# Two plain gate products made into Strassen products, and the last attention beside the first of them

**Profile.** The page is one execution under the profiler, slowest core; times in us unless marked ns, Lnnn a source line. Parts: engine busy times, 40 slices in busy tenths (PEclk is TensorE's granted clock), DMA queues, the critical chain, the costliest instruction groups (busy, mean ns, idle before and its releaser), DMA issues.

```text
span 1262.5 us, 18384 instructions
## 1 busy us (share of the span) xinstructions
PE 1249.9 (99%) x7031; PEld 1077.6 (85%) x7031; DVE 830.1 (66%) x1479; ACT 625.2 (50%) x1169; POOL 62.0 (5%) x103
## 2 busy tenths in 40 slices
PE   9999999999999999999999999999999999999998
PEld 7887777899999998887888888888878788999986
DVE  5377776697676588788565677764545525975664
ACT  5366666554445455665634333653344633453633
POOL 1000000100000000001200000000000000000000
PEclk9999999999999999999999999999999999999999
DMA  7268988168667855564515987022211122453531
GB/s 251 101 172 250 241 218 238 61 215 242 156 195 221 222 158 194 187 230 171 196 67 164 265 245 210 34 101 100 100 67 67 67 73 95 137 214 115 186 134 67
DMA packets 35224, 202.87 MB, mean 161 GB/s; under 512 B 4536, under 2 KB 5820, under 8 KB 13376
## 3 DMA queue, kind: packets, MB, share of 16 engines
q1 hardware_dynamic: 24792, 144.34, 32.0%
q0 software_dynamic: 7200, 52.43, 18.0%
q10 hardware_dynamic: 3144, 4.92, 1.3%
HBM read 193.28 MB, written 46.15 MB: 190 GB/s over the span
## 4 chain that ended last, share of the span: by engine, by line
PE 93%; DVE 3%; issue 1%; DMA 1%; ACT 1%; POOL 1%; ACTq 0%; SPq 0%; POOLq 0%; DVEq 0%
PE bank L2240 23%; PE bank L2242 23%; PE bank L2241 23%; PE sc L2240 3%; PE sc L2241 3%; PE sc L2242 3%; PE sc L2417 3%; PE tp L2426 2%; PE ob L2483 1%; PE ob L2441 1%; DVE w_lo L1410 1%; POOL rstd L692 1%; PE bank L2358 1%; PE bank L2367 1%; PE bank L2348 1%
## 5 line engine op out<-in xcount | busy, mean ns | idle before, releaser
L1410 DVE TENSOR_TENSOR w_lo<-w_raw,w_hi 128x512 fp32r<-128x512 f32 (+1 forms) x389 | 284.8, 778 | 160.8 <-ACT w_hi L820 159.9
L2240 PE MATMUL bank<-xT_hi,w_hi 128*128 128x512 f32 (+1 forms) x960 | 350.5, 365 | 1.6 <-issue 1.3
L2242 PE MATMUL bank<-xT_hi,w_lo 128*128 128x512 f32 (+1 forms) x960 | 339.1, 353 | 0.0
L2241 PE MATMUL bank<-xT_lo,w_hi 128*128 128x512 f32 (+1 forms) x960 | 338.6, 353 | 0.0
L820 ACT ACTIVATE w_hi<-w_raw 128x512 fp32r<-128x512 f32 (+1 forms) x389 | 247.8, 693 | 139.4 <-PE bank L2242 104.8
L2240 PEld LDWEIGHTS bank<-xT_hi,w_hi 128*128 128x128 f32 x960 | 181.8, 189 | 28.7 <-issue 6.4
L2242 PEld LDWEIGHTS bank<-xT_hi,w_lo 128*128 128x128 f32 x960 | 181.6, 189 | 25.5
L2241 PEld LDWEIGHTS bank<-xT_lo,w_hi 128*128 128x128 f32 x960 | 182.0, 190 | 22.5 <-issue 1.2
L2240 PE MATMUL bank<-act_hi,w_hi 128*128 128x256 f32 (+1 forms) x288 | 95.2, 331 | 0.0
L2242 PE MATMUL bank<-act_hi,w_lo 128*128 128x256 f32 (+1 forms) x288 | 95.1, 330 | 0.0
L2241 PE MATMUL bank<-act_lo,w_hi 128*128 128x256 f32 (+1 forms) x288 | 95.1, 330 | 0.0
(11 more groups left out here) (313 smaller groups left out, 2143.7 us busy)
## 6 DMA issues: line engine op xcount, KB each, us to landing
w_raw<-in_weights SPq DMA_DIRECT2D x89, 1024.0 KB, 5.0
sum_dram<-in_weights POOLq DMA_DIRECT2D x30, 1024.0 KB, 8.7
w_raw<-sum_dram SPq DMA_DIRECT2D x20, 1024.0 KB, 4.8
sum_dram<-sum_dram POOLq DMA_DIRECT2D x10, 1024.0 KB, 7.1
arena<-in_weights SPq DMA_DIRECT2D x7, 1024.0 KB, 10.4
act_f<-in_weights POOLq DMA_DIRECT2D x6, 1024.0 KB, 10.2
arena<-in_weights POOLq DMA_DIRECT2D x4, 1024.0 KB, 11.6
act_lo<-act_lo SPq DMA_DIRECT2D x24, 128.0 KB, 5.5
```

The lines of the kernel that those rows point to most:

```text
L1410: nc.vector.tensor_tensor(w_lo[SPLIT_AT[b]][:, cols], w_raw[SLOT[b]][:, cols], w_hi[SPLIT_AT[b]][:, cols].bitcast(F32), ALU.subtract).then ...
L2240: nc.tensor.matmul(ps, hi_l, hi_r, start=first, stop=False, skip_group_check=onto)
L2241: nc.tensor.matmul(ps, hi_l, lo_r, start=False, stop=False, skip_group_check=onto)
L2242: return nc.tensor.matmul(ps, lo_l, hi_r, start=False, stop=last, skip_group_check=onto)
```

**Old kernel.**

- median of three runs: 1264.25 us
- profiled execution, its own time: 1264.27 us
- its span: 1262.5 us
- TensorE busy: 1249.9 us (99%)
- TensorE weight loads busy: 1077.6 us (85%)
- VectorE busy: 830.1 us (66%)
- ScalarE busy: 625.2 us (50%)
- GpSimd busy: 62.0 us (5%)
- chain that ended last: PE 93%, DVE 3%
- HBM read, written: 193.28 MB, 46.15 MB

**Task.**

```python
# h = rms_norm(x): 512 x 1024; all arrays float32
qh = q.reshape(bsz, s, DSA_HEADS, DSA_HEAD_DIM)          # the DSA attention: four heads of 128
q_lat = jnp.einsum('bshd,hld->bshl', qh, w_uk)
# scores of the index heads, top_k(score, 128), softmax over the keys taken, then
o = jnp.einsum('bqhl,hld->bqhd', o_lat, w_uv)
...
y_a, y_b, y_c, y_d = ...                                  # four branches, 512 x 512 each, b is the DSA attention
branch_d = jnp.einsum('nbsw,nwd->bsnd', ys, w_branch)     # each 512 x 512 by 512 x 1024
g = jax.nn.sigmoid(gates.reshape(bsz, s, N_BRANCH, d))    # gates = h @ w_in[:, gates]: four of 1024 x 1024
merged = jnp.sum(g * branch_d, axis=2)
return x + merged @ w_out
```

**Patch.** Gates a and d are computed as Strassen products too, all four with a new order of the seven products, and with two pairs of banks for each gate in place of three. The second half of each quarter is added straight from its bank. Branch a's product moves ahead of b_q and b_z and is kept in `merged`; its gate is multiplied onto it later. All attention steps stand in gate a, one at the first K step of each chunk, four for each product. The forms are made beside branch a, b_q and b_z, and what is left of the top-k rounds stands ahead of them. The two parts of y_c are written to HBM and read back after the attention, so that the forms have their place.

```diff
-GATE_QUADS = {"c": 0, "b": 1}
-G_11, G_SUM_1, G_12, G_SUM_2, G_SUM_3, G_22, G_SUM_4 = range(PRODUCTS)
-GATE_BANK = (0, 2, 0, 1, 1, 1, 2)
+GATE_QUADS = {br: i for i, br in enumerate(ORDER)}
+GATE_OPERANDS = ("11", "12", "sum2", "sum1", "pair", "sum4", "22")
+GATE_X = ("x11", "x21", "t2", "t1", "t3", "x22", "t4")
+G_11, G_12, G_SUM_2, G_SUM_1, G_PAIR, G_SUM_4, G_22 = range(PRODUCTS)
+GATE_BANK = (X, V, X, V, X, V, X)
+GATE_OPENS = (G_11, G_12, G_SUM_1)
+N_BESIDE = 4
...
+    for half in range(2):
+        add(f"branch_{ORDER[0]}{half}", 1, 4)
     add("b_q", 2, 4)
     add("b_z", 2, 4)
...
+        slot = {"a": 0, "d": 2, "c": 1, "b": 2}
+        sig_piece = [view(2048, 2, S), view(3072, 2, S), act_f32[:, 0, 6:8, :], act_f32[:, 1, 6:8, :]]
+        form_raw = {"t1": view(2048, KW, ST), "t2": view(3072, KW, ST),
+                    "t3": act_f32[:, 1, 4:6, :].rearrange("p c (x s) -> p (c x) s", s=ST), "t4": view(2048, KW, ST)}
+        form_hi, form_lo = up_form_hi, up_form_lo
+        y_hi, y_lo = ([part[:, KW * i:KW * i + KW, :] for i in range(3)] for part in (act_hi, act_lo))
+        yc_hi, yc_lo = (arena_r[:, at:at + KW * S].rearrange("p (c s) -> p c s", s=S) for at in (0, SOFT))
...
-        gate_bank = [[sc[0], sc[1]], [tp, ob], [bank[2], bank[3]]]
+        gate_bank = [[[bank[2], bank[3]], [bank[0], bank[1]]], [[bank[0], bank[1]], [bank[2], bank[3]]],
+                     [[sc[0], sc[1]], [tp, ob]], [[sc[0], sc[1]], [tp, ob]]]
...
-            loads(FIRST["d_z"], FIRST["quad1"])
+            loads(FIRST["d_z"], FIRST["b_q"] + 1)
+            sp.wait_ge(y_split["c"], KW)
+            for i, part in enumerate((y_hi, y_lo)):
+                sp.dma_start(yc_dram[i, :, :], part[slot["c"]].rearrange("p c s -> p (c s)").bitcast(F32)).then_inc(yc_spilled, 16)
+            loads(FIRST["b_q"] + 1, FIRST["quad2"] + 2)
             sp.wait_ge(ydsa_ready, BH)
             sp.dma_start(g_post[:, :], dram["final_g"].partition_broadcast(P)).then_inc(gpost_loaded, 16)
-            loads(FIRST["quad1"], N_OPERANDS)
+            sp.wait_ge(o_free, O_DSA + BH)
+            sp.wait_ge(yc_spilled, 32)
+            for i, part in enumerate((yc_hi, yc_lo)):
+                sp.dma_start(part.rearrange("p c s -> p (c s)").bitcast(F32), yc_dram[i, :, :]).then_inc(yc_loaded, 16)
+            loads(FIRST["quad2"] + 2, N_OPERANDS)
...
+            def round_form(i):
+
+                act.wait_ge(form_made, i + 1)
+                nc.scalar.activation(form_hi[FORMS[i]], form_raw[FORMS[i]], ACT.Copy).then_inc(form_rounded, 1)
+
+            for half in range(2):
+                b = FIRST[f"branch_{ORDER[0]}{half}"]
+                for c in range(KW):
+                    read_out(merged[:, KW * half + c, :], USE[f"branch_{ORDER[0]}{half}"] + c)
+                split(b + 2)
             for i in range(2):
+                round_form(i)
                 for c in range(2):
                     read_out(bq[:, 2 * i + c, :], USE["b_q"] + 2 * i + c)
                 split(FIRST["b_q"] + i + 2)
+            act.wait_ge(yc_spilled, 32)
+            round_form(2)
             act.wait_ge(y_split["d"], BH)
             for i in range(2):
                 for c in range(2):
                     step(small, 1)
                     read_out(sz[:, 2 * i + c, :], USE["b_z"] + 2 * i + c, ACT.Silu)
                 split(FIRST["b_z"] + i + 2)
+
+            block_done(act, FIRST["b_z"] + 1)
+            round_form(3)
 
...
+            dsa = attention(U_DSA, N_UNITS, dsa_out)
 
             def gate_quad(br):
 
+                f = GATE_QUADS[br]
                 b = FIRST[f"quad{f}"]
+                beside = dsa if f == 0 else iter(())
+
+                def copy_out(i, first, tok, func=ACT.Copy, scale=1.0):
+                    for h, place in enumerate(sig_quarter(first, tok)):
+                        quad_done(act, f, i, h)
+                        nc.scalar.activation(place, bank_half(gate_bank[f][GATE_BANK[i]][h]), func, scale=scale).then_inc(gate_copied, 1)
 
                 def sigmoid(first, tok, folds, scale):
+                    for h, place in enumerate(sig_quarter(first, tok)):
+                        act.wait_ge(gate_folded, 6 * f + folds + h + 1)
+                        nc.scalar.activation(place, place, ACT.Sigmoid, scale=scale).then_inc(sig_done, 1)
+
+                for i in range(PRODUCTS):
+                    if i == 1:
+                        if f == 0:
+                            act.wait_ge(form_split, len(FORMS))
                         else:
+                            act.wait_ge(gate_add, KD * (f - 1) + (2 if f == 1 else KW))
+                        copy_out(G_11, 0, 0)
+                    if i == 3:
+                        if f:
+                            act.wait_ge(gate_add, KD * (f - 1) + (6 if f == 1 else KW))
+                        copy_out(G_SUM_2, 0, 1)
+                        sigmoid(0, 0, 0, 1.0)
+                    if i == 4:
+                        if f:
+                            act.wait_ge(gate_add, KD * f)
+                        copy_out(G_SUM_1, KW, 1)
+                    if i == 6:
+                        sigmoid(KW, 1, 2, -1.0)
+                    parts = split_parts(b + i + 1) if f or i else iter(())
+                    step_between(beside, N_BESIDE, parts)
+                    step(parts, PARTS)
+                    if f == 2 and 1 <= i <= KW:
+                        block_done(act, FIRST["branch_d1"])
+                        nc.scalar.activation(y_hi[slot["b"]][:, i - 1, :], sz[:, i - 1, :], ACT.Copy).then_inc(y_rounded["b"], 1)
+                sigmoid(0, 1, 4, 1.0)
+                copy_out(G_22, KW, 0, ACT.Sigmoid, -1.0)
                 if f == 0:
+                    return
                 split(b + PRODUCTS + 1)
                 for half in range(2):
                     if br == ORDER[-1]:
                         for j in range(4 * half, 4 * half + 4):
+                            act.wait_ge(gate_add, KD * (N_BRANCH - 1) + j + 1)
                             nc.scalar.activation(mT_hi[:, j, :], merged[:, j, :], ACT.Copy).then_inc(merged_rounded, 1)
                     if half == 0:
                         split(b + PRODUCTS + 2)
 
+            for br in ORDER:
+                gate_quad(br)
 
             split(FIRST["out0"] + 1)
             for h in range(2):
...
-            for b in range(FIRST["c"], FIRST["b_q"]):
+            for b in range(FIRST["c"], FIRST["branch_a0"]):
                 step_between(fox, 2 * len(PAIR_AT), parts, conv)
                 parts = split_parts(b + 2)
             step(parts, PARTS)
             step(conv, 4)
             step(fox, U_DSA)
-            for b in range(FIRST["b_q"], FIRST["gate_a0"]):
-                step(rounds, 2)
-                split(b + 2)
             step(rounds, TT * TOPK)
+            gate_steps = [0]
+
+            def gate_form(n):
+                form(n, form_raw, form_step, form_made, gate_steps)
+
+            def split_form(n):
+
+                dve.wait_ge(form_rounded, FORMS.index(n) + 1)
+                nc.vector.tensor_tensor(form_lo[n], form_raw[n], form_hi[n].bitcast(F32), ALU.subtract).then_inc(form_split, 1)
+
+            gate_form("t1")
+            split(FIRST["branch_a0"] + 2)
+            gate_form("t2")
+            split(FIRST["branch_a1"] + 2)
+            split_form("t1")
+            split(FIRST["b_q"] + 2)
+            dve.wait_ge(yc_spilled, 32)
+            gate_form("t3")
+            split_form("t2")
+            split(FIRST["b_q"] + 3)
+            gate_form("t4")
+            split_form("t3")
+            split(FIRST["b_z"] + 2)
+            split(FIRST["b_z"] + 3)
+            split_form("t4")
 
...
+            dsa = attention(U_DSA, N_UNITS, dsa_out)
 
             def gate_quad(br):
 
+                f = GATE_QUADS[br]
                 b = FIRST[f"quad{f}"]
+                beside = dsa if f == 0 else iter(())
+
+                def fold(i, first, tok, copied):
+                    for h, place in enumerate(sig_quarter(first, tok)):
+                        dve.wait_ge(gate_copied, 8 * f + copied + h + 1)
+                        quad_done(dve, f, i, h)
+                        nc.vector.tensor_tensor(place, place, bank_half(gate_bank[f][GATE_BANK[i]][h]), ALU.add).then_inc(gate_folded, 1)
+
+                def gate_branch(first, tok, what, count):
+                    for h, place in enumerate(sig_quarter(first, tok)):
+                        dve.wait_ge(what, count + h + 1)
+                        for c in range(2):
+                            dve.wait_ge(*freed(USE[f"branch_{br}{first // KW}"] + 2 * h + c))
+                        part = merged[:, first + 2 * h:first + 2 * h + 2, ST * tok:ST * tok + ST]
+                        nc.vector.tensor_tensor(part, part, place, ALU.mult).then_inc(gate_add, 1)
+
+                for i in range(PRODUCTS):
+                    if i == 2:
+                        fold(G_12, 0, 0, 0)
+                    if i == 4 and f == 0:
```

(178 more changed lines are left out.)

145 lines of the change are left out of this document (10 added, 135 removed).

**Estimate beforehand.** TensorE was taken to bound the kernel, busy without a gap at full clock from 885 to 1125 us. 1264.25 - 7.0 + 6.5 gave about 1263.7 us; the forecast was 1263.5 us, range 1258.5 to 1269.5.

**Outcome.** Run time stayed within half a per cent, up by 0.24%.

The changed kernel takes 1267.05 us in the median of twelve runs (1265.43 to 1269.02), against 1264.38 us (1263.53 to 1264.55) for the kernel before on the same chip: ratio 1.0024, 95% interval 1.0017 to 1.0031. It is slower by 2.7 us, and its runs scatter 3.6 us where those twelve of the kernel before scatter 1.0 us.

What follows compares the result with a forecast made beforehand.

Steps and rivals of the forecast that it cites:

- the sum itself: Whole kernel: 1264.25 us less 7.0 saved plus 6.5 of added waits, about 1263.7 us.
- The saving: Gates a and d: a plain gate at 43.5 us becomes a Strassen gate at 40.0; two gates save 7.0 us.
- The three waits: TensorE waits for b_q's split (about 1 us), splits after b_z (about 1.5), the olat copy at the fourth product (3 to 4).
- smaller ones: Further small waits of TensorE beside the three named ones, 0.5 us together.
- The way to the slower side: Six products with attention: ScalarE and VectorE lag some 2 us in each, giving 1270 us; slower by over 0.2%: chance 0.33.
- the third wait: Fourth product: ScalarE's copies, sigmoids, table loads, exp, transposed copy and split precede the olat copy TensorE wants; 3 to 4 us.
- full clock for granted: Between 885 and 1125 us TensorE is busy without a gap at full clock.
- whether they stay ahead of TensorE: Transfers stay ahead, since gate c's stage already runs at 188 GB/s without a gap; no cost was added.

**Why the prediction was wrong.**

The forecast was 1263.5 us, 0.75 us below the kernel before; the kernel took 1267.05 us, 2.7 us above it, still inside the range of 1258.5 to 1269.5 us. The step that failed is the sum itself, which held a saving and the waits of TensorE and nothing else. It left out, as if they were nothing, the lower clock that can follow a wait (1.7 us in the profiled execution) and the longer close of the program (1.3 us).

**What slowed it.** Making two plain gate products into Strassen products saves 6.4 us of TensorE. Against that stand 6.0 us of new waits of TensorE, 1.7 us (in the profiled execution) lost at the lower clock behind one of them, and 1.3 us at the close of the program for sixteen more transfers of GpSimd. The sum is -6.4 + 6.0 + 1.7 + 1.3 = +2.6 us, where the spans differ by 2.3 and the medians by 2.7. The main cause is the waits with the low clock behind them: with the first pair of sigmoids moved behind the attention, which took the wait of 2.9 us away, the kernel took 1262.11 us, and with the wait of 1.8 us at b_q gone as well and the remaining one of 1.3 us replaced by one of 1.7 us it took 1260.68 us, 3.8 us faster than before.

**The saving, forecast as 7.0 us, is 6.4.** The mechanism was right and the size a little off: the forecast divided a window of 32 us by the 269 matmuls that touched it. Counted from its first matmul to the first one after it, the Strassen gate c of the kernel before is 40.3 us for 336:

```profile
1088.01 0.28 PE L2240 MATMUL sc<-xT_hi,w_hi 128*128 128x256 f32 x1
...
1128.32 0.45 PE L2240 MATMUL bank<-act_hi,w_hi 128*128 128x512 f32 x1
```

That is 0.120 us each and 3.2 us less than the 43.5 us of a plain gate, twice.

**The three waits, forecast as 1, 1.5 and 3 to 4 us, are 1.8, 1.3 and 2.9 us.** Each came where it was named: at b_q, the product behind branch a, whose weights VectorE splits behind the last top-k rounds and the form t1 (a sum of quarters of the input); at the start of the attention, behind VectorE's split of the form t4; and at the attention's product with `w_uv` beside the fourth product of gate a, which needs a copy that ScalarE makes behind its burst of copies, sigmoids and table loads. Their sum is 6.0 us; 6.5 was forecast, smaller ones included. The first was sized too small by 0.8 us: the split's first quarter was ready near 907.5 us, as forecast, but TensorE stood ready for it at 905.7 and not at 906.6. About half of that is only a shift of the whole profiled execution by 0.46 us (the first of the last top-k rounds begins at 890.48 in place of 890.94 us). Moving the split ahead of the form took away just the first wait (1264.11 us in place of 1267.05), and moving two sigmoids by two attention steps removed the third and left one of 0.6 us (1263.19 us). So these were waits from the order on one engine.

**The way to the slower side was named wrongly.** It was to be a lag of ScalarE and VectorE that repeats in each of six products, some 2 us each, to 1270 us (six of 2 us in place of the third wait make 1272 by the forecast's own terms). It does not repeat: ScalarE was late once, by one burst of 4.8 us, and the only other wait in gate a is the 1.3 us in its first product. The ScalarE: Activation LUTs page of the Trainium skill (section What ACT_TABLE_LOAD costs) gives 1283 ns for a table load and about as much again for a drain behind it, 2.66 us for a switch. The trace of the changed kernel agrees on the load, 1.28 us, but shows the next activation 0.02 us behind it (987.05 + 1.28 = 988.33, then 988.35), so the two switches cost 2.6 us here and not 5.3.

**Two terms were missing, and they decide the sign.** The first is the clock. The forecast took full clock for granted, since every stage before showed 1.00, and priced a wait at its own length. Right behind the 2.9 us wait the granted clock was 0.51 for 3.4 us, half speed, which costs 1.7 us. In the kernel with that wait removed, the same happened behind the 1.8 us wait. It does not happen in each execution: two profiled executions have the 1.8 us wait with full clock behind it. The scatter of 3.6 us goes with the clock: of the twelve runs of the changed kernel the five with a mean clock of 0.998 average 1266.4 us and the five with 0.996 average 1268.1 us. With the first and the third wait gone the scatter was 1.1 us in six runs. But the kernel before is not free of it either: three of 40 runs of it took 1266.0 to 1266.2 us with a mean clock of 0.997, where its medians are 1264.25 and 1264.49 us.

The second is the close. The forecast asked of the transfers only whether they stay ahead of TensorE, and they did: with the sixteen more transfers of 1 MB that GpSimd issues alone added to the kernel before, TensorE was busy for all of the 140 us in which they ran. But GpSimd's closing instruction grew from 4.75 to 6.06 us and the kernel took 1265.47 us in place of 1264.25. The forecast treated transfers that nothing waits for as free.

**What stays open.** When a wait is followed by the lower clock and when not is not settled by these runs, nor is it shown that the wait is its cause. Of seven profiled executions three have such a stretch before the end, each at a wait of 1.8 or 2.9 us; in one it began 0.8 us before the wait had ended. No run took all waits away, and where the clock fell in the three slowest runs of the kernel before was not profiled. That moving one split gained 2.9 us and not 1.8 fits one place less for the clock to fall, but was not tried apart.

**To carry to other kernels.**

When TensorE is busy 99% of the time at full clock, price a new wait at more than its length: at waits of 1.8 and 2.9 us it ran at half clock for 3.4 us in some executions, another 1.7 us, and once for 6.0 us, another 3.0 us. Before work of a helping engine is put beside a tight chain, look at what that engine must deliver next and by when: two sigmoids with two table loads cost 2.9 us ahead of a copy that TensorE wants and 0.6 us two steps later. Where the slower runs of one kernel have the lower mean clock (1268.1 us at 0.996 against 1266.4 us at 0.998 here), look at the clock row by row, and run the kernel before often enough to see its own scatter: 1.0 us in 12 runs was 3.0 us in 31.

**What the hardware showed that was not expected.**

GpSimd's closing instruction got longer when GpSimd had issued more transfers, though they had landed over 300 us before: 4.75 us with 50 of them and 6.05 to 6.06 us with 66, in all six kernels that have the sixteen more of 1 MB each. A wait of TensorE of only 1.8 us can be followed by 3.4 us at the lower clock.
